# Mixture-of-experts stage of a two-layer decoder step: two 64-row experts per tile, in the order of their token counts, with token lists from products

## The chip, the cores and the metric

The kernel runs on one core of a Trainium2 chip. The metric is device time in microseconds (us) for one launch. TensorE (PE), VectorE (DVE), ScalarE (ACT), GpSimd (POOL) and SyncE (SP) run beside each other and wait for each other by semaphores; 16 DMA engines move data between HBM and the on-chip memory.

## The reference

Two layers, 512 prompt tokens and 8 sample tokens (520 together) of width 1024, all in float32. Layer 0 mixes tokens by an mLSTM, layer 1 by an attention over selected keys; both also attend to 256 memory tokens. Each layer ends in the hierarchical mixture of experts: every token chooses one of 4 groups, and in it 2 of 8 experts.

```python
g_prob = softmax(xf @ wg + bg); g_sel = argmax(g_prob); g_w = g_prob[g_sel]
e_logits = (xf @ we + be)[group g_sel]                  # 8 of 32
top_p, top_i = top_k(softmax(e_logits), 2); top_p /= sum(top_p)
gate = one_hot(g_sel) * (g_w * within)                  # 2 of 32 are not zero
for g in range(4):                                      # 8 experts of each group
    h = silu(xf @ w_gate) * (xf @ w_up)                 # 1024 -> 256
    out += (h * gate) @ w_down                          # 256 -> 1024
x = layer_norm(ALPHA * x + out)
```

In the attention of layer 1 a prompt query sees the 128 keys of highest index score among those before it; the logits are q.k, a bias by distance, and minus infinity elsewhere.

## The kernel before

**Layout.** Everything runs on one core, stage after stage, with `stage_end` as a barrier of four engines. Tokens lie in five tiles (four of 128, one of 8). A float32 product of 128 x 512 is one `T.matmul` in the code and two MATMUL instructions in the trace.

**Routing** (`dve_route`, from L1776). After the barrier DVE makes two one-hot arrays `oh1`, `oh2` of 32 experts for the five tiles. PE counts, by products with a triangle and with ones (L1038 to L1043), how many tokens of an expert stand ahead of each token. DVE works out for every token and choice a cell, that is tile and row; each expert has a tile of 128 rows, and what is over goes into up to 8 more tiles. POOL zeroes a list in HBM, scatters the token numbers into it with ten indirect DMAs (L2074), reads it back (L2077), and gathers the first tiles (L2093).

**Experts** (`pe_experts` and its fellows for ACT, DVE, POOL and SP). One step is one tile of 128 rows of one expert. PE multiplies the turned tokens with gate and up (L891, 8 products of 128 x 512), turns the next tile's tokens (L866), multiplies the last tile's hidden values with down (L878, 4 products), and turns the hidden values (L900). ACT and DVE copy what was turned, make `silu(gate) * up`, and copy the output. Weights are in four slots; SP loads 3 x 1 MiB for tile t + 4 when the down product of tile t is done (L2277), and stores the output tile to HBM (L2286). Steps run in groups of four, in a loop on the engines. Rows of a tile that no token fills are computed with token 0. At the end POOL gathers the two output rows of each token (L2107, ten indirect DMAs), and DVE weighs and adds them (L1948, L1950) ahead of the norm.

**Attention of layer 1** (`pe_dsa`, `dve_dsa`). 8 heads x 4 query tiles are 32 units of width 128, 256, 384 and 512. For a unit PE adds three products in a bank: q.k, the bias, and the identity times `MASK`. DVE takes the negative maximum of the bank (L1655), ACT the exponential (L1244), DVE scales (L1662), PE turns the result (L541), DVE copies it (L1374) and PE multiplies with the values (L758). Between the units PE multiplies sample tokens with pages of `cache_v`, in strips of 32 columns (L774); SP loads these pages one by one (L2207) when the strips before are used.

Of the kernel before, what the change touches and what calls it, by code (L numbers as in the profile page):

```python
# [35 lines left out]
GRP = 4  # L36
# [4 lines left out]
       ("iota", NE), ("e8", 64), ("e84", 32), ("seln", 4 * 128), ("hsel", 8), ("e64", 8), ("tokid", NT),  # L41
       ("iota8", 8), ("h32", 4), ("e32", 8), ("quad", 8), ("own4", 8), ("b4", 4), ("pmk", 32)]
# [11 lines left out]
def constants():  # L54
# [23 lines left out]
    put("tokid", 128.0 * np.arange(NT)[None] + p)  # L78
    put("iota8", np.tile(np.arange(8)[None], (128, 1)))
# [97 lines left out]
def build(nc, a, o, scratch):  # L177

    with ExitStack() as ctx:
# [156 lines left out]
        SC = {1: SC1, 2: SC2, 3: Region(mem, ct_at + 4 * TT, ct_at + 8 * TT).take(SEQ)}  # L336
        S_T = r1t
# [23 lines left out]
        WE = mo.take(GRP, 3, 2 * D)  # L361
# [4 lines left out]
        HT = mo.take(2, 128)  # L366
        OUT = mo.take(2, D)
# [5 lines left out]
        rt = {n: mo.take(NT, NE) for n in ("l2", "eq", "c", "oh1", "oh2", "l3", "both", "pos", "t")}  # L373
        rg = {n: mo.take(NT, NG) for n in ("e", "eq", "c", "oh")}
        rs = {n: mo.take(NT) for n in ("gm", "gw", "m1", "m2", "d", "e2", "w1", "mn", "g1", "g2")}
        cnt, over, incl, excl = mo.take(NE), mo.take(NE), mo.take(NE), mo.take(NE)
        et1, et2, et3 = mo.take(8, NE), mo.take(8, NE), mo.take(8)
        ngf = mo.take(2)
        r2 = {n: mo.take(2 * NT) for n in ("e", "p", "q", "ot", "t", "row", "cell")}
        ROWI = mo.take(2, NT, dtype=U32)  # L380
        CELLI = mo.take(2, NT, dtype=U32)
        TOKI = mo.take(NT, dtype=U32)
        ETI = mo.take(8, dtype=I32)
        NGI = mo.take(1, dtype=I32)
        LZ = mo.take(LW, dtype=U32)
        LST = mo.take(LW, dtype=U32)
        IDX = mo.take(GRP, dtype=U32)
# [20 lines left out]
        def stage_end(eng, name):  # L408
# [15 lines left out]
            "amax", "anorm", "lnvar", "lnstd", "lnscale", "lnx", "gained", "x_norm", "x1_out", "kix_in0", "kix_in1", "v_in0", "v_in1", "v_used", "own_ready", "kv_in0", "kv_in1", "kv_in2", "kv_in3",  # L424
            "kv_done", "wm_ready", "smask", "sqm", "lnew", "smax", "sexp", "snorm", "pnew", "pm8", "krow_out", "experts_out",
            "ohs_in", "router_in", "lnf_in", "router_lin", "router_exp", "e2_lin", "e2_exp", "route_ready",
            "table_ready", "zeroed", "scattered", "ids_in", "y_in0", "y_in1", "y_in2", "y_in3", "y_in4", "cells_ready")}
        moe = [{n: sem(f"{n}_{l}") for n in (
            "w_in0", "w_in1", "w_in2", "w_in3", "gathered0", "gathered1", "turned_a", "turned_b", "xe_a", "xe_b",
            "gu_done", "silu", "h_made", "h_turned", "ht_ready", "down_done", "out_a", "out_b", "put0", "put1",  # L430
            "picked")}
            for l in range(DEPTH)]

# [37 lines left out]
        VALUES_AT = {3 * b + 9: b for b in range(NB)}  # L471
        block = ctx.enter_context(nc.Block())
# [227 lines left out]
        def pe_dsa(pe):  # L700
# [32 lines left out]
            def logits(n):  # L733
                h, i = units[n]
                p0, w = (h % 2) * 64, (i + 1) * 128
                if i == 0:
                    pe.wait_ge(s["hk_in%d" % (h % 2)], 16 * (h // 2 + 1))
                if h == 0:
                    pe.wait_ge(s["mask_ready"], i + 1)
                x0 = 384 - i * 128  # L740
                product(pe, ("al", h, i), "act",
                        [(AQT[p0:p0 + 64, h // 2, i * 128:(i + 1) * 128], AKT[p0:p0 + 64, h // 2, 0:w]),
                         (C("flip"), HK[:, h % 2, x0:x0 + w]),
                         (ident, MASK[:, i, 0:w])], 128, w)
# [111 lines left out]
        def pe_experts(pe, l):  # L856


            m = moe[l]

            def turn_tokens(par, count):
                pe.wait_ge(m["gathered%d" % par], count)
                v = XE[:, par, :].rearrange("r (p k) -> r k p", k=KD)
                for half, name in ((0, "turned_a"), (1, "turned_b")):
                    for q in range(4):
                        mm_ = T.transpose(psum[:, 4 + half, q * 128:(q + 1) * 128], v[:, 4 * half + q, :], ident)  # L866
                    mm_.then_inc(m[name], 1)

            def down(j, t):

                pe.wait_ge(m["ht_ready"], t + 1)
                if not (isinstance(t, int) and t < 1):
                    pe.wait_ge(m["out_a"], t)
                    pe.wait_ge(m["out_b"], t)
                for half in range(2):
                    for q in range(2):
                        c0 = q * D + half * 512
                        mm_ = T.matmul(psum[:, 2 + half, :], HT[:, q, :], WE[:, j, 2, c0:c0 + 512],  # L878
                                       start=(q == 0), stop=(q == 1))
                mm_.then_inc(m["down_done"], 1)  # L880

            def step(g, j, first):
                t = 4 * g + j
                pe.wait_ge(m["w_in%d" % j], 48 * (g + 1))
                pe.wait_ge(m["xe_a"], t + 1)
                pe.wait_ge(m["xe_b"], t + 1)
                if not (first and j < 2):
                    pe.wait_ge(m["h_made"], t - 1)
                wv = WE[:, j, 0:2, :].rearrange("p m (k f) -> p k m f", k=KD)
                for k in range(KD):  # L890
                    mm_ = T.matmul(psum[:, j % 2, :].rearrange("p (m f) -> p m f", m=2), XET[:, j % 2, k, :],  # L891
                                   wv[:, k], start=(k == 0), stop=(k == KD - 1))
                mm_.then_inc(m["gu_done"], 1)
                turn_tokens((j + 1) % 2, 16 * (2 * g + (j + 1) // 2 + 1))
                if not (first and j == 0):
                    down((j - 1) % GRP, t - 1)
                pe.wait_ge(m["h_made"], t + 1)
# [5 lines left out]
            pe.wait_ge(s["table_ready"], l + 1)  # L903
            groups = pe.value_load(NGI[0:1, 0:1], min_val=0, max_val=(MTILES - NE) // GRP) + NE // GRP
            turn_tokens(0, 16)
            for j in range(GRP):
                step(0, j, True)
# [1501 lines left out]
```

## Time and profile before

| what | value |
|---|---|
| median of 3 runs | 2119.52 us (2119.0 to 2125.15) |
| the profiled execution | 2120.42 us |
| its span | 2118.7 us |
| granted TensorE clock, mean | 0.856 |
| PE busy | 1754.9 us (83%) |
| PE, expert lines L891, L878, L866, L900 | 456.9, 230.5, 71.3 and 25.1 us |
| DVE, ACT, POOL busy | 771.7, 326.4 and 290.9 us |
| DMA | 400.42 MB, mean 189 GB/s |

The span is time from the first to the last instruction. Busy shares are averages over stages; the two expert stages (about 480 to 906 us and 1640 to 2066 us of the span) are 40% of it. In the chain, time is put down to whatever was waited for last.

### The profile page before, as it was taken

What the parts mean: (1) busy time and instruction counts of PE and PEld (TensorE: products, weight loads), DVE (VectorE), ACT (ScalarE), POOL (GpSimd) and SP (SyncE); (2) the same over time, 40 slices, a digit from 0 to 9 for tenths busy, and PEclk for the clock granted to TensorE, in tenths of its full rate; (3) what the DMA queues carried; (4) which work ended last, traced back from release to release, by engine and by line L of the source; (5) the groups of instructions that cost most, each with busy time, mean ns of one, the idle gap of its engine ahead of it and who ended that gap; (6) DMA issues with size and microseconds to landing.
All of it is one profiled execution on the core that took longest, in us unless ns stands there. A gap on an engine that the chain in (4) does not pass through costs nothing. (4 is left out here: it accounts for less than half of the span.)

```text
span 2118.7 us, 17726 instructions
## 1 busy us (share of the span) xinstructions
PE 1754.9 (83%) x5764; PEld 933.6 (44%) x5764; DVE 771.7 (36%) x1529; ACT 326.4 (15%) x677; POOL 290.9 (14%) x354
## 2 busy tenths in 40 slices
PE   7999987882999999919978993598698299999990
PEld 4454753352444444416743461244335144444440
DVE  1330477133121111160645399733713311211216
ACT  1101242010111111120011230111111011111111
POOL 0111120022110010040000181000002210110105
PEclk9999966885999999959956895799787599999995
DMA  6131045016599999544354121055501669999953
GB/s 223 52 145 60 16 151 182 0 41 258 219 363 367 367 365 373 223 170 151 88 190 116 44 76 60 10 176 185 178 1 41 268 235 368 369 367 367 367 205 121
DMA packets 125728, 400.42 MB, mean 189 GB/s; under 512 B 27751, under 2 KB 31911, under 8 KB 101078
## 3 DMA queue, kind: packets, MB, share of 16 engines
q1 hardware_dynamic: 107678, 338.93, 45.0%
q0 software_dynamic: 17984, 60.69, 7.6%
q8 instruction: 33, 0.54, 0.1%
q14 instruction: 33, 0.27, 0.0%
HBM read 348.57 MB, written 51.06 MB: 189 GB/s over the span
## 5 line engine op out<-in xcount | busy, mean ns | idle before, releaser
L492 PE MATMUL psum<-mem 128*128 128x512 f32 (+12 forms) x2044 | 754.7, 523 | 48.0 <-DVE mem L1647 21.1
L492 PEld LDWEIGHTS psum<-mem 128*128 128x128 f32 (+7 forms) x2044 | 369.0, 196 | 388.1 <-issue 309.0
L891 PE MATMUL psum<-mem 128*128 128x512 f32 x1024 | 456.9, 598 | 2.4 <-DVE mem L1874 2.4
L891 PEld LDWEIGHTS psum<-mem 128*128 128x128 f32 x1024 | 190.2, 191 | 224.0 <-issue 224.0
L878 PE MATMUL psum<-mem 128*128 128x512 f32 x512 | 230.5, 592 | 2.3 <-DVE mem L1886 2.3
L1881 DVE TENSOR_TENSOR mem<-mem,psum 128x256 f32<-128x256 f32 x64 | 27.1, 423 | 423.1 <-ACT mem L1307 423.1
L878 PEld LDWEIGHTS psum<-mem 128*128 128x128 f32 x512 | 92.1, 190 | 94.9 <-issue 92.2
L541 PE MATMUL psum<-mem 128*128 128x128 f32 (+11 forms) x370 | 71.0, 329 | 73.3 <-DVE mem L1730 27.7
L1976 POOL TENSOR_TENSOR mem<-mem 128x1024 f32<-128x1024 f32 (+1 forms) x20 | 52.4, 2619 | 503.7 <-ACT mem L1264 503.7
L866 PE MATMUL psum<-mem 128*128 128x128 f32 x528 | 71.3, 279 | 58.8 <-DMA mem<-x,mem 58.8
L1070 ACT ACTIVATE mem<-psum 128x260 f32<-128x260 f32 (+9 forms) x131 | 58.6, 470 | 348.7 <-PE psum L492 245.7
L1870 DVE COPY mem<-psum 128x512 f32<-128x512 f32 x64 | 44.4, 693 | 182.4 <-PE psum L878 182.4
L866 PEld LDWEIGHTS psum<-mem 128*128 128x128 f32 x528 | 70.2, 192 | 89.9 <-DMA mem<-x,mem 59.0
L1374 DVE COPY mem<-psum 128x256 f32<-128x256 f32 (+7 forms) x90 | 40.9, 463 | 171.5 <-PE psum L492 157.2
L541 PEld LDWEIGHTS psum<-mem 128*128 128x128 f32 (+11 forms) x370 | 49.4, 156 | 116.2 <-DVE mem L1730 34.3
L2084 POOL COPY mem<-mem 128x1 uint32 (+1 forms) x68 | 12.6, 185 | 597.0 <-PE psum L866 592.5
L1307 ACT ACTIVATE mem<-psum 128x256 f32<-128x256 f32 x64 | 24.7, 386 | 423.4 <-PE psum L891 423.4
L485 PE MATMUL psum<-mem 128*128 128x128 f32 (+1 forms) x176 | 32.7, 349 | 66.1 <-DVE mem L1764 54.5
L1295 ACT ACTIVATE mem<-psum 128x512 f32<-128x512 f32 x64 | 38.4, 600 | 216.3 <-PE psum L878 216.3
L2093 POOL DMA_INDIRECT mem<-x,mem x66 | 63.9, 968 | 30.4 <-issue 23.7
L1566 DVE MAX8 mem<-mem 8x8 f32<-8x1025 f32 (+3 forms) x80 | 65.9, 823 | 2.6
L1567 DVE MATCH_REPLACE8 mem<-mem 8x1025 f32<-8x1025 f32 (+3 forms) x80 | 64.5, 806 | 0.0
(320 smaller groups left out, 1328.2 us busy)
## 6 DMA issues: line engine op xcount, KB each, us to landing
mem<-in_w_exp_gate SPq DMA_DIRECT2D x64, 1024.0 KB, 7.2
mem<-in_w_exp_up SPq DMA_DIRECT2D x64, 1024.0 KB, 9.6
mem<-in_w_exp_down SPq DMA_DIRECT2D x64, 1024.0 KB, 12.1
expert_out<-mem SPq DMA_DIRECT2D x64, 512.0 KB, 13.1
mem<-in_cache_k SPq DMA_DIRECT2D x64, 256.0 KB, 2.9
mem<-in_cache_v SPq DMA_DIRECT2D x64, 256.0 KB, 2.9
mem<-in_w_in_mlstm SPq DMA_DIRECT2D x5, 2048.0 KB, 8.5
mem<-in_w_in_dsa SPq DMA_DIRECT2D x5, 2048.0 KB, 9.1
```

What stands on the lines that cost most here:

```text
L492: mm_ = T.matmul(bank[:rows, at:at + ncol], lhs, rhs, start=(k == 0), stop=(k == len(terms) - 1))
L541: mm_ = T.transpose(bank[:n, at:at + p], src, ident[:p, :p])
L866: mm_ = T.transpose(psum[:, 4 + half, q * 128:(q + 1) * 128], v[:, 4 * half + q, :], ident)
L878: mm_ = T.matmul(psum[:, 2 + half, :], HT[:, q, :], WE[:, j, 2, c0:c0 + 512], start=(q == 0), stop=(q == 1))
L891: mm_ = T.matmul(psum[:, j % 2, :].rearrange("p (m f) -> p m f", m=2), XET[:, j % 2, k, :], wv[:, k], start=(k == 0), stop=(k == KD - 1))
L1070: ring.free(A.activation(dst, bank, func, scale=scale), key)
L1374: ring.free(V.tensor_copy(dst, bank), key)
L1566: seq(dve, "dve", V.max(m8[:src.shape[0]] if src.shape[0] == 128 else s8[:src.shape[0]], src))
L1567: seq(dve, "dve", V.match_replace(work, m8[:src.shape[0]] if src.shape[0] == 128 else s8[:src.shape[0]], src, TAKEN))
L1870: V.tensor_copy(OUT[:, (j - 1) % 2, 512:1024], psum[:, 3, :]).then_inc(m["out_b"], 1)
L1976: P.tensor_tensor(X[:n, i], X[:n, i], gb[:n, 0], ALU.mult).then_inc(s["gained"], 1)
L2093: P.indirect_dma_start(XE[:, j % 2, :], None, xd, bass.IndirectOffsetOnAxis(ap=IDX[:, j:j + 1], axis=0)).then_inc(m["gathered%d" % (j % 2) ...
```

## The change

**Order of experts.** Experts 0 to 3 come first, whatever their counts (their weights are on the way before routing is known). The other 28 are ranked by their number of tokens, on chip: PE multiplies `both` with ones for the counts, as a row and as a column (new bank `count`), DVE compares keys `64 * count + (31 - e)`, and PE makes the list `ETI` of experts in order of rank (bank `rank`). SP reads the expert of each load from it.

**Tiles.** `STEPS` lists 17 steps: experts of rank (0, 1) and (2, 3) as pairs, ranks 4, 5 and 6 alone with 128 rows, and twelve pairs from (7, 8) to (29, 30). In a pair an expert has 64 rows, and the strips `psum[0:64]` and `psum[64:128]` hold the two products. Rank 31 is the first turn of a loop that also takes tokens over the 64 or 128 rows of their expert, 128 rows a turn. In the loop nothing overlaps with the turn before, and one weight slot is used.

**Lists.** Ten products of one-hot arrays `LA` (row) and `LB` (tile, times token number) give the list of token numbers per tile in a bank. From it DVE makes `GETI`, rows to gather, and `PUTI`, rows of the scratch `y` to write; an empty row has an index out of bounds, and the indirect DMA leaves it out. The output of a tile is scattered by POOL by token and choice, so that SP can load both choices of each tile in order with one plain DMA for each of the five. HBM lists, the start-up stores of zeros to `y` and the scattered cells are gone.

**Loads.** Gate and up have a semaphore of their own and are loaded when the gate and up product is done; down, when the down product is.

**Attention.** The product with the identity is gone; DVE adds `MASK` to the bank with `tensor_tensor_reduce`, keeps the negated sum in `ML` and its minimum in `anm`; ACT reads `ML` instead of the bank.

```diff
-GRP = 4
+SLOTS = 4
+FULL = 3
+STEPS = [(0, 1), (2, 3)] + [(4 + f,) for f in range(FULL)] + [(q, q + 1) for q in range(4 + FULL, NE - 1, 2)]
...
+            def strips(slots):
+                n = 128 // len(slots)
+                return [(j, slice(n * i, n * (i + 1))) for i, j in enumerate(slots)]
+
+            def gate_up(par, slots):
+                wv = [WE[:, j, 0:2, :].rearrange("p m (k f) -> p k m f", k=KD) for j, _ in strips(slots)]
+                for k in range(KD):
+                    for w, (j, rows) in zip(wv, strips(slots)):
+                        mm_ = T.matmul(psum[rows, par, :].rearrange("p (m f) -> p m f", m=2), XET[:, par, k, rows],
+                                       w[:, k], start=(k == 0), stop=(k == KD - 1))
+                mm_.then_inc(m["gu_done"], 1)
...
+            with pe.Fori(0, loops) as g:
+                pe.wait_ge(m["w_gu%d" % LAST_SLOT], 32 * (g + LAST_USE))
...
+                gate_up(1, [LAST_SLOT])
+                turn_tokens(1, 16 * (g + (NS + 1) // 2 + 1))
...
+                turn_hidden()
...
+                down([LAST_SLOT])
...
-                         (C("flip"), HK[:, h % 2, x0:x0 + w]),
-                         (ident, MASK[:, i, 0:w])], 128, w)
+                         (C("flip"), HK[:, h % 2, x0:x0 + w])], 128, w)
...
+                    ins = V.tensor_tensor_reduce(ML[:, n % 2, 0:w], bank[:, 0:w], MASK[:, i, 0:w], -1.0, 3e38, ALU.add,
+                                                 ALU.min, anm[:, n:n + 1])
+                    ring.free(ins, ("al", h, i))
...
+            for t in range(NS):
+                if t + 2 <= NS:
+                    fetch(t % 2, GETI[:, t + 2:t + 3], t + 1)
+                put(t % 2, t, PUTI[:, t:t + 1])
...
+            for t in range(NS):
+                sp.wait_ge(m["gu_done"], t + 1)
+                for q in STEPS[t]:
+                    if q + SLOTS < NE:
+                        load_gate_up(q % SLOTS, expert(slice(q + SLOTS, q + SLOTS + 1)))
+                if t > 0:
+                    sp.wait_ge(m["down_done"], t)
+                    for q in STEPS[t - 1]:
+                        if q + SLOTS < NE:
+                            load_down(q % SLOTS, expert(slice(q + SLOTS, q + SLOTS + 1)))
```

On PE, in an expert step of layer 0, this stands in the kernel before (L866 and L900 turn tokens and hidden values, L891 is gate and up, L878 down):

```order
L891 MATMUL psum<-mem 128x512 x8
L866 MATMUL psum<-mem 128x128 x8
L900 MATMUL psum<-mem 128x128 x2
L891 MATMUL psum<-mem 128x512 x8
L866 MATMUL psum<-mem 128x128 x8
L878 MATMUL psum<-mem 128x512 x4
```

and this after, where L912 is gate and up, L921 down, L901 tokens and L928 hidden values:

```order
L912 MATMUL psum<-mem 64x512 x16
L901 MATMUL psum<-mem 128x128 x8
L928 MATMUL psum<-mem 128x128 x2
L912 MATMUL psum<-mem 64x512 x16
L901 MATMUL psum<-mem 128x128 x8
L921 MATMUL psum<-mem 64x512 x8
```

A step of a pair has 16 and 8 products with 64 output rows where a step before has 8 and 4 with 128; the transposes of a step are the same, and there are 18 steps instead of 32 where no expert is over its rows.

On POOL, between the routing barrier and the first tiles, before (`token_ids` is the list in HBM, `x_0` the tokens):

```order
L2067 MEMSET mem 128x44
L2069 DMA token_ids<-mem 128x44
L2074 DMA token_ids<-mem 5632x1 x10
L2077 DMA mem<-token_ids 128x44
L2080 TENSOR_LOAD mem
L2080 ISA x2
L2084 COPY mem<-mem 128x1 x2
L2093 DMA mem<-x_0,mem 128x1024
```

and after (`expert_out` is the scratch `y`):

```order
L2161 MEMSET mem 128x2048
L2168 DMA mem<-x_0,mem 128x1024 x3
L2177 DMA expert_out<-mem 5120x1024
L2168 DMA mem<-x_0,mem 128x1024
L2177 DMA expert_out<-mem 5120x1024
```

The list's DMAs are gone, and the stores of the outputs now stand between the gathers on POOL's queue instead of on SP's.

## Rows read from the trace of the kernel before

**Rows 1.** The page: busy time; TensorE clock and DMA in 40 slices.

```profile
PE 1754.9 (83%) x5764; PEld 933.6 (44%) x5764; DVE 771.7 (36%) x1529; ACT 326.4 (15%) x677; POOL 290.9 (14%) x354
...
PEclk9999966885999999959956895799787599999995
DMA  6131045016599999544354121055501669999953
```

**Rows 2.** Chain in time in layer 1's experts: start, us, what.

```profile
1897.28 6.88 PE psum L891 x16
1908.71 6.88 PE psum L891 x16
```

**Rows 3.** Timeline of one expert step: start, us, engine, line.

```profile
571.83 1.06 PE L866 MATMUL psum<-mem 128*128 128x128 f32 x8
...
572.73 3.60 PE L878 MATMUL psum<-mem 128*128 128x512 f32 x8
...
576.16 0.39 PE L900 MATMUL psum<-mem 128*128 128x128 f32 x2
...
576.39 7.04 PE L891 MATMUL psum<-mem 128*128 128x512 f32 x16
```

**Rows 4.** Stretches: PE, PEld, DVE, ACT, POOL busy, PEclk, DMA share, GB/s.

```profile
505.00:510.00 5.00, 0.00 (x0) 0.00 (x0) 4.72 (x15) 0.00 (x0) 3.84 (x4) 0.50 1.02 421
...
700.00:800.00 100.00, 100.00 (x294) 49.01 (x293) 18.08 (x34) 13.24 (x25) 9.76 (x17) 1.00 1.00 365
...
885.00:890.00 5.00, 5.00 (x15) 2.34 (x14) 1.02 (x2) 0.60 (x1) 0.00 (x0) 1.00 0.26 105
```

**Rows 5.** The page, DMA issues: count, KB each, us to landing.

```profile
mem<-in_w_exp_gate SPq DMA_DIRECT2D x64, 1024.0 KB, 7.2
...
mem<-in_w_exp_down SPq DMA_DIRECT2D x64, 1024.0 KB, 12.1
expert_out<-mem SPq DMA_DIRECT2D x64, 512.0 KB, 13.1
```

**Rows 6.** Timeline of layer 0, from the one-hots to the first expert product.

```profile
490.12 0.33 DVE L1811 TENSOR_TENSOR mem<-mem 128x160 f32<-128x160 f32 x1
...
495.65 2.48 PE L1043 MATMUL psum<-mem 128*128 128x32 f32 x10
...
504.78 0.17 DVE L1848 CAST mem<-mem 128x10 uint32<-128x10 f32 x1
...
519.65 0.61 POOL L2077 DMA_DIRECT2D mem<-token_ids  x1 [1.33 <-DMA token_ids<-mem]
...
523.24 1.02 POOL L2093 DMA_INDIRECT mem<-x,mem  x1 [0.32 <-issue]
...
530.20 10.05 PE L891 MATMUL psum<-mem 128*128 128x512 f32 x16 [0.88 <-DVE mem L1874]
```

**Rows 7.** Timeline of the end of layer 0's experts.

```profile
901.72 0.60 ACT L1295 ACTIVATE mem<-psum 128x512 f32<-128x512 f32 x1 [4.49 <-PE psum L878]
...
906.02 0.15 DVE L1941 COPY mem<-mem 128x1 f32<-128x1 f32 x1 [3.59 <-DMA expert_out<-mem]
...
913.12 1.29 DVE L1948 SCALAR_TENSOR_TENSOR mem<-mem 128x1024 f32<-128x1024 f32 x1 [6.95 <-DMA mem<-expert_out,mem]
```

**Rows 8.** Timeline: products in strips of 32 columns, in the attention.

```profile
1374.76 1.93 PE L774 MATMUL psum<-mem 128*32 128x512 f32 x16
```

**Rows 9.** Groups of instructions: count, busy us, mean ns, idle before.

```profile
L1764 DVE TENSOR_TENSOR mem<-mem 128x1024 f32<-128x1024 f32 (+1 forms) x20 | 24.4, 1221 | 10.2 <-POOL mem L1976 10.1
...
L1655 DVE TENSOR_REDUCE mem<-psum 128x1 f32<-128x128 f32 (+3 forms) x32 | 15.6, 491 | 44.7 <-PE psum L492 44.7
```

**Rows 10.** Attention units, PE's waits: us in total, times, longest.

```profile
PE psum L774 <- DMA mem<-in_cache_v: 9.9, 6, 3.5
```

**Rows 11.** SP's page loads for one round of strips, from the timeline.

```profile
1428.77 7.96 SPq L2207 DMA_DIRECT2D mem<-in_cache_v  x8
```

**Rows 12.** The stretch around the longest of these waits, columns as in Rows 4.

```profile
1400.00:1420.00 20.00, 16.27 (x64) 6.94 (x57) 7.47 (x19) 2.48 (x8) 0.00 (x0) 0.83 0.70 215
```

More of the change, by code:

```diff
@@ L877, in down, with turn_hidden @@
                         c0 = q * D + half * 512
-                        mm_ = T.matmul(psum[:, 2 + half, :], HT[:, q, :], WE[:, j, 2, c0:c0 + 512],
-                                       start=(q == 0), stop=(q == 1))
+                        for j, rows in strips(slots):
+                            mm_ = T.matmul(psum[rows, 2 + half, :], HT[:, q, rows], WE[:, j, 2, c0:c0 + 512],
+                                           start=(q == 0), stop=(q == 1))
                 mm_.then_inc(m["down_done"], 1)
[L882 to L897, printed above, removed]
+            def turn_hidden():
                 hv_ = HH.rearrange("s (p q) -> s q p", q=2)
@@ L1312, in act_experts @@
[L1312 to L1320 removed]
+                if free is not None:
+                    act.wait_ge(m["h_made"], free)
@@ L1322, in _ @@
+            loops = act.value_load(NGI[0:1, 0:1], min_val=1, max_val=LOOP_MAX)
+            with act.Fori(0, loops) as g:
+                hidden(1, g + NS, g + NS)
+                tokens(1, g + NS + 2)
+                put_half(1, g + NS, 16 * (g + NS // 2))
         @block.scalar
@@ new lines, in dve_route @@
+            bank = ring.full(dve, (l, "rank"))
+            V.tensor_copy(ETI[0:1, 0:NE], bank[0:1, NE:2 * NE]).then_inc(s["routed"], 1)
+            ring.free(V.tensor_copy(x["rank"], bank[:, 0:NE]), (l, "rank"))
+            ring.read(dve, (l, "rank"))
+            S(V.tensor_scalar(x["cap"], x["rank"], 4.0, None, ALU.is_ge))
+            S(V.scalar_tensor_tensor(x["cap"], x["rank"], float(3 + FULL), x["cap"], ALU.is_le, ALU.mult))
+            S(V.tensor_scalar(x["cap"], x["cap"], 64.0, 64.0, ALU.mult, ALU.add))
@@ L1896, in dve_experts @@
-            with dve.Fori(1, groups) as g:
-                for j in range(GRP):
-                    step(g, j, False)
-            put_half(groups, 0, False)
-            return groups
+            for t in range(NS):
+                hidden(t % 2, t, t if t else None)
+                tokens((t + 1) % 2, t + 2)
+                if t > 0:
+                    put_half((t - 1) % 2, t - 1, 16 * ((t - 3) // 2 + 1) if t >= 3 else None)
+                hidden_turned(t)
+                if t == 0:
+                    dve.wait_ge(s["x1_out"], 16 * NT * (l + 1))
+                if t < NT:
+                    n = TILES[t][1]
+                    V.tensor_scalar(X[:n, t], X[:n, t], ALPHA, None, ALU.mult)
@@ L2098, in pool_experts @@
[L2098 to L2109 removed]
+            yd = scratch["y"]
```

483 lines of the change are left out of this document (269 added, 214 removed).

## The prediction

> **What bounds the kernel now.** I read the page's slices first. In the expert stages (slices 10 to 17 and 32 to 39) the granted clock is 9 and the DMA share 9 [rows 1]: two resources are near full, and the chain must say which ends last. It is PE: every link is a gate and up product, one per 11.43 us (1908.71 − 1897.28), and nothing else stands in the chain there [rows 2]. The timeline of a step gives the same sum: 3.60 + 0.39 + 7.04 us and what the transposes add, 11.44 in all, 0.43 us for each MATMUL instruction of a product [rows 3]. So a stage is 32 × 11.44 = 366 us and more. DMA is just behind: 365 GB/s in 100 us is 4.18 MB per 11.44 us, that is 3.15 MB of weights, 0.52 of rows gathered and 0.52 of rows stored, with a share of 1.00 [rows 4]. The chain's links are of layer 1 and the timeline of layer 0, with the same period, so I cost one stage and take both alike.
>
> So faster PE work gains only until DMA is the bound, and the question is how fast the weights stream once PE doesn't hold them.
>
> **The rate.** Experts 0 to 3 are under way before routing ends, and 28 × 3.146 = 88.1 MB per layer come behind them. With PE idle the burst of the first weights ran at 421 GB/s with a share of 1.02 [rows 4]; with PE busy and rows moving between them it was 365, share 1.00. A stretch with one row store shows 105 GB/s at a share of 0.26, so 404 GB/s while it moves, or 1.3 us for 128 rows: 10 ns for each row of 4 KB [rows 4]. After, an expert's rows are few (1040 filled rows a layer where 33 tiles × 128 rows moved), so the mix is nearer to the burst; PE reads beside it, as in the slower stretch. I take 400 for the weights, with ends at 365 and 421.
>
> **Expert stage after, layer by layer.**
> *Start.* Routing has five more count products and a rank product, some 17 small DVE operations at 0.17 to 0.33 us, a few of 160 to 1280 columns that cost 0.35 to 1.5 by 128x1024 in 1.22 us [rows 9], and 10 list products at 0.25 us for each of 20 instructions, as L1043 takes 2.48 for ten [rows 6]. From the counts at 498.13, 2.5 us for products gives 500.6, DVE until 510.7, the lists until 515.7, the index arrays until 516.7. Gone are the scatters, the read back and POOL's list between 504.78 and 523.24. From the first gather to the first product it stays 6.96 us (523.24 to 530.20), so the first product begins at 523.6, 6.6 us earlier; it takes 10.05 at the low clock, as now, and ends at 533.7 [rows 6].
> *Stream.* Loads for later experts start behind it: 88.1 MB / 0.400 = 220.2 us, and 2 × 1040 × 0.010 = 20.8 for rows, with 0.5 to issue: 775.2. Two more until it lands: 777.2. A down product of the last pair (3.7): 780.9. Then expert rank 31 in the loop, where nothing overlaps: 7.04 + 1.05 for transposes + 1.2 for ACT and DVE (0.60 and as much [rows 7]) + 3.6 = 12.9, so 793.8. Copy, store and its landing: now 4.3 and 1.0 us from the last down product to the read at 906.02 [rows 7], so 799.1. Layer 1 ends **106.9 us** earlier (906.0 − 799.1).
> *Layer 0 has a second turn.* With the inputs of the reference one expert among 0 to 3 has 88 tokens in layer 0, 24 over its 64 rows; in layer 1 none is over. The turn asks for its weights when the turn before has let the slot go: 0.5 + 5.2 for the last matrix (of 7.2 and 12.1 us to land when queued [rows 5]; alone less) + 2 = 7.7, then 12.9, and 2.5 since PE has waited and its clock may be at the lower level for part: 23.1. Layer 0 saves **84**.
> *PE under it.* A pair costs PE 16 products of 64 rows for gate and up and 8 for down. In strips they cost the time of half as many if they run side by side. The only row on that: 16 instructions in strips of 32 take 1.93 us [rows 8], where one behind the other would be 16 × 0.43 = 6.9 and four abreast 1.72. So a pair is about 11.4 + 0.8 for four changes of strip width (0.2 each, from 1.93 − 1.72), 12.2 us; DMA needs 6.29 MB / 0.400 + its rows = 16.9. PE is hidden with 4.7 us to spare per pair, and waits for weights there, where it never did. The three single tiles of 128 rows are 11.44 of PE against 8.0 to 9 of DMA, but the loads queued ahead by then keep DMA busy; I cost them at nothing, and 3 × 2.7 = 8 us a layer if that cover fails. If PE's clock falls in its waits, as in a stretch around a wait in the attention (0.83 of full [rows 12]), part of a pair runs at 1.2 GHz and takes twice as long; 4.7 us of slack covers most of that.
>
> *Queues.* A put on POOL stands ahead of the next gather but one and waits for ACT's and DVE's copy; the gather behind it then has a whole step before it is needed. Nothing added. SP waits for gate and up, then down, by turns, so gate and up of an expert are asked for a down product earlier than now. Reading outputs back by SP's plain loads instead of ten indirect ones takes 6.95 us until the first sum [rows 7]; two plain loads of 512 KB are 2.5 at 404 GB/s and 2 to 3 to land, about 5.1: **−2 a layer, −4**.
>
> **Attention.** The product with the identity goes: two instructions, on average 320 columns, so 0.43 × 320/512 × 2 = 0.54 us, × 32 units = 17 us of PE. Not all of it arrives. DVE's reduce of a bank (0.49 us [rows 9]) becomes an addition with minimum that writes too, 0.5 to 0.7. And between units PE already waits 9.9 us for the pages of `cache_v`, six times, 3.5 the longest [rows 10]: a round of pages takes SP 7.96 us to issue [rows 11] and about 3 to land, against some 12.7 us between rounds. Taking PE work from between makes these waits longer. I take **−8**, between −3 (waits and DVE eat most) and −17. Start-up stores, earlier key loads and the constants' size lie under other work: 0, or 0.2 if not.
>
> **Sum.** 106.9 + 84 + 4 + 8 = 203. Against the profiled execution's 2120.4 that is 1917.4; the median of the runs is 0.9 below it, so 1917, 9.6% faster. What a measurement can tell from no change is about 0.3%.
>
> **Rivals.**
> *Stream at the old rate* (0.25). If 365 GB/s is what DMA gives while PE reads, pairs are DMA-bound at 6.29 MB / 0.367 = 17.1 + rows. Stream and rows then take 240.0 + 20.8, the stages end near 818.6 and 842.3: savings of 87.4 and 63.7, with 12 for the rest 163, so 1957. For it: a hundred microseconds at share 1.00 [rows 4]. Against it: that mix was a quarter small rows, and PE set its pace. The Trainium skill ("DMA: Bandwidth & Descriptors", section "Where 436 GB/s comes from") says that between HBM and SBUF the HBM side binds, at about 358 GB/s; that points to this rival and a little past it, 1969 by an estimate from that figure alone. The burst's 421 [rows 4] disagrees with it as a ceiling, which is why this rival isn't the forecast.
> *Stream at the burst's rate* (0.20). 420 GB/s: ends at 788.5 and 811.5, 24 − 2 us less in all: 1896. For it the burst, and the 404 of a row store [rows 4].
> *The strips don't run side by side* (0.07), the case on the slow side. With 64 columns a pair would cost twice its products: 14.1 + 7.2 + 1.1 + 0.8 = 23.2 us, above DMA's 16.9. Fourteen pairs at 23.2 and three singles at 11.44 are 359, and 6 more for the first pair at the low clock; from 523.6, with 12.9 and 5.3 for the last turn and the end, that is 907 in layer 1 and 23 more in layer 0. One us is lost in the one, 24 in the other, and 12 come from the rest: 2133, 0.6% slower. It decides from a pair of 22.7 us on (13 us less over 28 pairs is even). Rows 8 speak against it. Between them, at a factor of 1.5 (a pair 16.3 + changes, and clock losses on top), PE would be the bound in parts: about 1983 (0.04).
> *No turn over* (0.04). If the counts or the loop differ from what I worked out, layer 0 saves as layer 1: 1894. The change then does not use its loop twice.
> *The lists or the ranking cost more than I think* (0.04): POOL's and DVE's small operations on one register or index at a time could take 10 us a layer more, 1937.
>
> **How the numbers follow.** Forecast 1917, chance 0.36 for 1905 to 1930. The rivals have 0.25 (1957), 0.20 (1896), 0.07 (2133), 0.04 (1983), 0.04 (1894) and 0.04 (1937). The range takes in both rates with the bounds of attention (+5, −9) and the start (±5): 1896 − 9 − 5 and further to 1870 for both together with a shorter turn, and 1957 + 5 + 12 to 1982 for the singles uncovered. About 0.12 lies outside. Slower by over 0.3% is the strips' case but for 0.01 where it comes out even: 0.06; within 0.3%: 0.02, with 0.01 for what I haven't named; faster: 0.92.
>
> **What the profile after should show.** The strips: gate and up of a pair, 32 instructions, in 7.0 to 7.4 us, not 14. The stream: a share near 1.00 over the pairs with about 400 GB/s, period 16 to 17.5 us per pair, PE waiting for the weights 4 us each and its clock in places below 1. The first product near 524. The read of the outputs near 799 (plus 0 to 2) after layer 1's shift, near 822 in layer 0. A wait for cache_v above 10 us. I am wrong in the main step if the pairs' period is 11 to 13 us with PE never waiting (then DMA is faster than I hold), or above 20 with PE full; in the layer 0 step if no second turn of about 23 us stands there.

## The result, and the profile after

The changed kernel takes 1996.22 us (median of 4 runs, 1993.29 to 1999.6) against 2120.96 for the kernel before: the ratio is 0.941, with a 95% interval of 0.9385 to 0.9435. It is 125 us or 5.9% faster. The forecast was 1917, 9.6% faster, with a range that ended at 1982. The sign was right, the size was not, and 1996 lies outside.

The profiled execution took 1993.29 us, its span is 1991.2. Its page, busy time and slices, answers to [rows 1]:

```profile
PE 1523.9 (77%) x5522; PEld 773.5 (39%) x5522; DVE 721.4 (36%) x1467; ACT 284.9 (14%) x596; POOL 252.5 (13%) x265
...
PEclk9989975795689888858966797578769758988895
DMA  6121045104688998344264213026620168899933
```

PE has lost 231 us of work and the span only 127.5. In the expert stages the DMA digits are mostly 8 and 9, where nearly all were 9, and the clock digits are 8 and 9 too. Neither PE nor DMA is full all the time any more, so something else may set the pace.

The first question is where the time went. Each layer has two points that both traces show: its first gate and up product, and the moment when DVE has seen the layer's last output stored. Cut at these four points, the executions compare so, in us:

| stretch | before | forecast | after |
|---|---|---|---|
| start to layer 0's first expert product | 530.2 | 523.6 | 522.4 |
| layer 0's experts, first product to last output | 375.8 | 298.6 | 335.0 |
| from there to layer 1's first expert product | 784.9 | 768.3 | 773.6 |
| layer 1's experts | 375.1 | 275.5 | 310.8 |
| last output to the end | 52.7 | 50.7 | 49.5 |

The forecast's column is its own sum: 822.2 − 523.6 and 799.1 − 523.6 for the experts, 6.6 + 2 + 8 off 784.9. The miss is in the expert stages: 36 us in layer 0 and 35 in layer 1. What stood there is in the chain of waits of the kernel after, here from two of the twelve pairs (start, us, what; pieces of "issue" and queue overhead under 0.6 us left out):

```profile
653.57 9.05 DMA mem<-x,mem
...
662.67 1.97 PE psum L901 x8
664.64 5.49 PE psum L921 x16
...
670.15 0.70 DVE mem L1962
...
671.71 1.01 POOL expert_out L2177
...
673.02 8.74 DMA mem<-x,mem
```

In [rows 2] each link was a gate and up product. Here that product isn't in the chain at all. The chain is a ring: gather of a tile's tokens 9.05, turning them 1.97, down product 5.49, copy of the output 0.70, 0.85 until POOL starts, issue of the store on POOL 1.01, 0.30 more, and then the next gather. It goes round once in 19.4 us here (673.02 − 653.57), in 18.2 as a mean over ten pairs of layer 0. The chain has this form from the first down product on, the three single tiles included; its first gathers (start, us, what):

```profile
549.15 12.19 DMA mem<-x,mem
...
571.18 7.80 DMA mem<-x,mem
```

The list of waits says how long PE stands idle for it (us in total, times, longest):

```profile
PE psum L901 <- DMA mem<-x,mem: 130.9, 33, 7.9
```

PE turns tokens 39 times in the two layers and waits for them 33 times. The windows of the same stretch (columns as in [rows 4]) show DMA with something to spare, most of it at the start:

```profile
560.00:600.00 40.00, 33.44 (x100) 15.74 (x102) 7.39 (x14) 4.37 (x8) 4.04 (x4) 0.88 0.77 294
600.00:650.00 50.00, 38.20 (x158) 14.81 (x156) 5.79 (x11) 4.16 (x8) 6.06 (x6) 0.90 0.91 351
...
700.00:750.00 50.00, 41.73 (x174) 15.25 (x172) 6.05 (x12) 4.75 (x9) 6.08 (x6) 0.87 0.95 372
```

The shares of 0.91 and 0.95 leave two readings open: a late gather, or a DMA that is all but full and makes everything land late. The timeline shows the gather's place in one step (start, us, engine, line):

```profile
706.01 7.10 PE L912 MATMUL psum<-mem 128*64 128x512 f32 x32
...
706.39 1.42 SPq L2374 DMA_DIRECT2D mem<-in_w_exp_down  x2
...
707.25 1.01 POOL L2177 DMA_INDIRECT expert_out<-mem  x1 [15.16 <-DVE mem L1962]
...
708.57 1.02 POOL L2168 DMA_INDIRECT mem<-x,mem  x1 [0.30 <-issue]
...
717.54 1.97 PE L901 MATMUL psum<-mem 128*128 128x128 f32 x8 [4.44 <-DMA mem<-x,mem]
```

POOL had waited 15.16 us for the output to be copied, with the gather behind that wait, though the buffer for it had been free since the tokens before were turned. Once issued the gather has one gate and up product to land in, 7.10 us, of which 2.6 are gone already. It lands after 9.0. The strips do what was forecast, 32 instructions in 7.10 us.

### The profile page after: what moved, and what is told of

It is laid out like the page before. It is cut to its first block, busy times and chain, and to the rows that moved or that the text cites. A ratio compares the mean times of both kernels' runs of the same rounds, so it can differ in the third digit from the quotient of the medians.

```text
span 1991.2 us, 16644 instructions
## 1 busy us (share of the span) xinstructions
PE 1523.9 (77%) x5522; PEld 773.5 (39%) x5522; DVE 721.4 (36%) x1467; ACT 284.9 (14%) x596; POOL 252.5 (13%) x265
## 2 busy tenths in 40 slices
DMA packets 116369, 348.50 MB, mean 175 GB/s; under 512 B 31559, under 2 KB 35655, under 8 KB 91318
## 4 chain that ended last, share of the span: by engine, by line
PE 50%; DVE 19%; DMA 16%; SPq 5%; issue 5%; POOL 2%; ACT 2%; POOLq 0%; PEldq 0%; DVEq 0%; PEld 0%; ACTq 0%
PE psum L531 27%; DMA mem<-x,mem 13%; PE psum L921 8%; DVE mem L1635 4%; DVE mem L1634 3%; PE psum L901 3%; SPq L2267 3%; PE psum L912 3%; PE psum L580 2%; POOL expert_out L2177 2%; PE psum L1067 1%; DVE mem L1962 1%; DVE mem L2046 1%; SPq L2273 1%; PE psum L566 1%
## 5 line engine op out<-in xcount | busy, mean ns | idle before, releaser
L912 PE MATMUL psum<-mem 128*64 128x512 f32 (+1 forms) x1040 | 269.8, 607 | 11.2 <-DMA mem<-in_w_exp_up 8.4
L921 PE MATMUL psum<-mem 128*64 128x512 f32 (+1 forms) x520 | 170.2, 740 | 4.2 <-DVE mem L1976 4.2
L901 PE MATMUL psum<-mem 128*128 128x128 f32 x312 | 60.4, 354 | 130.9 <-DMA mem<-x,mem 130.9
L912 PEld LDWEIGHTS psum<-mem 128*64 128x64 f32 (+1 forms) x1040 | 90.6, 145 | 165.5 <-issue 162.6
L901 PEld LDWEIGHTS psum<-mem 128*128 128x128 f32 x312 | 48.9, 206 | 162.3 <-DMA mem<-x,mem 145.3
L1972 DVE TENSOR_TENSOR mem<-mem,psum 128x256 f32<-128x256 f32 x37 | 15.6, 423 | 264.3 <-ACT mem L1374 264.3
L2177 POOL DMA_INDIRECT expert_out<-mem x37 | 37.2, 1006 | 517.1 <-DVE mem L1962 515.5
L921 PEld LDWEIGHTS psum<-mem 128*64 128x64 f32 (+1 forms) x520 | 51.4, 179 | 99.5 <-issue 96.9
L1966 DVE COPY mem<-psum 128x512 f32<-128x512 f32 x39 | 27.0, 693 | 153.8 <-PE psum L901 153.8
L524 PE MATMUL psum<-mem 128*128 128x128 f32 (+1 forms) x176 | 32.5, 347 | 63.7 <-DVE mem L1838 52.7
L1962 DVE COPY mem<-psum 128x512 f32<-128x512 f32 x37 | 25.7, 693 | 147.1 <-PE psum L921 147.1
L1651 DVE TENSOR_TENSOR mem<-mem,psum 128x1024 f32<-128x1024 f32 x32 | 38.9, 1215 | 47.5 <-DMA mem<-in_cache_k 40.3
L524 PEld LDWEIGHTS psum<-mem 128*128 128x128 f32 (+1 forms) x176 | 28.3, 208 | 70.4 <-DVE mem L1838 58.1
```

The source lines that it names most:

```text
L524: mm_ = T.transpose(bank[:, j * n:j * n + n], v[:, 4 * half + j, :], ident[:n, :n])
L912: mm_ = T.matmul(psum[rows, par, :].rearrange("p (m f) -> p m f", m=2), XET[:, par, k, rows], w[:, k], start=(k == 0), stop=(k == KD - 1))
L921: mm_ = T.matmul(psum[rows, 2 + half, :], HT[:, q, rows], WE[:, j, 2, c0:c0 + 512], start=(q == 0), stop=(q == 1))
L2177: P.indirect_dma_start(yd, bass.IndirectOffsetOnAxis(ap=at, axis=0), OUT[:, par, :], None, bounds_check=2 * TT * (l + 1) - 1, oob_is_err=False
```

## Experiments

**The gather ahead of the store.** One edit on POOL:

```diff
             fetch(1, GETI[:, 1:2], None)
+            fetch(0, GETI[:, 2:3], 1)
+            fetch(1, GETI[:, 3:4], 2)
             for t in range(NS):
-                if t + 2 <= NS:
-                    fetch(t % 2, GETI[:, t + 2:t + 3], t + 1)
+                if t + 4 <= NS:
+                    fetch(t % 2, GETI[:, t + 4:t + 5], t + 3)
                 put(t % 2, t, PUTI[:, t:t + 1])
```

> The changed kernel with one edit on POOL: the gather of the tokens of step t + 4 is issued ahead of the store of step t's outputs, where the gather of t + 3 stood behind it. Theory (POOL's order): a gather that stands behind the store can only be issued when the down product is done, and has one gate and up product (7.1 us) to land in, where it takes about 9; PE's wait for tokens, 131 us in all, then falls under 20, the DMA share over the twelve pairs goes from 0.90 to 0.96 to 1.00, and the time from 1996 to between 1950 and 1965. Rival (DMA is full anyway): the wait for tokens falls as well, but comes back as a wait for weights, and the time stays at 1988 to 2000.

Measured: 1909.02 us, ratio 0.8984 (0.8968 to 0.9000), 87 us faster than the changed kernel. The theory's range was 1950 to 1965, so it had the direction right and the size too small. A second set of runs gave 1913.62, ratio 0.901 (0.8988 to 0.9032). The windows of its trace:

```profile
560.00:600.00 40.00, 39.86 (x154) 18.32 (x154) 8.73 (x16) 5.73 (x11) 6.07 (x6) 1.00 1.01 419
600.00:650.00 50.00, 41.41 (x186) 15.87 (x184) 6.42 (x12) 4.75 (x9) 7.06 (x7) 0.93 1.02 420
...
700.00:750.00 50.00, 40.80 (x182) 15.75 (x178) 7.44 (x14) 5.34 (x10) 5.99 (x6) 0.93 0.99 407
```

and its waits:

```profile
PE psum L912 <- issue: 55.5, 18, 5.2
...
PE psum L901 <- DMA mem<-x,mem: 13.3, 3, 6.5
```

The wait for tokens fell from 130.9 us to 13.3. PE now stands idle for 55.5 us ahead of gate and up products. The profile calls that wait "issue"; that it is for weights is read from the DMA, which runs at 420 GB/s with a share of 1.02 there. The rival (DMA is full anyway) is out: DMA moved 294 to 372 GB/s while the ring held it back and moves 407 to 420 without.

The timelines show where layer 0 gained, by the starts of its down products (start, us): the first and the fifth in the changed kernel, then the same two in fetch_first.

```profile
542.55 3.65 PE L921 MATMUL psum<-mem 128*64 128x512 f32 x16
...
608.15 3.60 PE L921 MATMUL psum<-mem 128*128 128x512 f32 x8
```

```profile
540.35 3.65 PE L921 MATMUL psum<-mem 128*64 128x512 f32 x16
...
587.08 3.60 PE L921 MATMUL psum<-mem 128*128 128x512 f32 x8
```

These four steps took 65.6 us and take 46.7: 19 of the 41 to 44 us that layer 0's experts gain are lost by the ring before the twelve pairs begin, the rest in them.

A smaller lead, one place on POOL and not two:

> The changed kernel with the gather one place earlier on POOL instead of two: it is issued one down product earlier, so it has a whole step (16 us or more) where it had 7.1. If lead is what counts, one place does nearly all: 1909 to 1925. If the full DMA makes a gather take over 16 us, about half of the gain is lost: 1950.

Measured: 1912.5 us, ratio 0.9012 (0.8993 to 0.9031), the same as fetch_first within the intervals. So one place is enough: what costs is the position behind that one store's wait.

**Why a gather took 9 us.** First a wait on SP ahead of the loads of the down weights:

> The changed kernel, but SP asks for the down weights only when the gather that POOL issues about then has landed. Theory that the landing (8.9 us from issue) is long because 2 MB of down weights stand in front of it: it lands in 3 to 5 us, PE's wait for tokens falls by 4 us a step, the DMA stands still for that time, and the two about cancel: 1980 to 2010. Rival (the gather is slow by itself, whatever is in front): it still takes 8 to 9 us, and the time rises by 4 us or more a step, to over 2080.

Measured: 1997.01 us, ratio 0.9395 (0.9375 to 0.9415). The wait named a gather that had always landed by then, so nothing was delayed and the run says nothing on the question, though its time lies in the range of the theory. It serves as a second look at the changed kernel, and as that it agrees to 1 us. With the wait on the gather that is under way:

```diff
                     sp.wait_ge(m["down_done"], t)
+                    if t + 2 <= NS:
+                        sp.wait_ge(m["gathered%d" % (t % 2)], 16 * ((t + 2) // 2 + 1))
                     for q in STEPS[t - 1]:
```

> The changed kernel, but SP asks for the down weights only when the gather of the next but one tile, which POOL issues at about that time, has landed (in down_late the wait named the gather before it, which had landed long before, so nothing was delayed there). If the gather takes 9 us because 2 MB of down weights stand in front of it, it lands in 3 to 5 us, PE waits 4 us less for tokens in each step, and the time falls by up to 60 to about 1940, less what the DMA then stands still: 1940 to 2000. If the gather is slow by itself, it still takes 8 to 9, the down weights come late, and the time rises above 2040.

Measured: 2035.99 us, ratio 0.9583 (0.9566 to 0.9601). Its timeline, one step (the two loads of down weights come at 706.94, behind the gather now; SP's four others stand ahead of it):

```profile
688.57 0.34 SPq L2370 DMA_DIRECT2D mem<-in_w_exp_gate  x1
...
690.59 0.83 SPq L2370 DMA_DIRECT2D mem<-in_w_exp_up  x1
...
695.68 1.02 POOL L2168 DMA_INDIRECT mem<-x,mem  x1 [0.31 <-issue]
...
706.19 1.97 PE L901 MATMUL psum<-mem 128*128 128x128 f32 x8 [5.96 <-DMA mem<-x,mem]
...
706.94 1.44 SPq L2374 DMA_DIRECT2D mem<-in_w_exp_down  x2
```

The gather took 10.5 us, and by the trace the down weights asked for before it had landed when it was issued. The kernel became 40 us slower, near what the second theory asked for (above 2040). But the edit also moved the four loads of gate and up, 4 MB, to 5 to 7 us ahead of the gather. So it tells only that down weights in front of the gather are not needed for it to be slow. That a gather isn't slow by itself is to be seen in the changed kernel, at the first tile of layer 0, where the DMA has little else to do (window and timeline):

```profile
514.00:519.50 5.50, 0.00 (x0) 0.00 (x0) 1.63 (x6) 0.00 (x0) 2.11 (x2) 0.50 0.34 100
```

```profile
515.01 1.10 POOL L2168 DMA_INDIRECT mem<-x,mem  x1 [32.97 <-DVE mem L1946]
...
519.55 1.94 PE L901 MATMUL psum<-mem 128*128 128x128 f32 x8 [6.50 <-DMA mem<-x,mem]
```

4.5 us there, 9.0 between the weights; from 600 to 780 us of this trace the gathers land 5.5 to 10.9 us after their issue, 8.8 in the median. Is it the loads queued in front of it? The pages of the profile speak against that. The first line is the changed kernel's, the second fetch_first's (the last number is us from issue to landing):

```profile
mem<-in_w_exp_down SPq DMA_DIRECT2D x65, 1024.0 KB, 8.0
```

```profile
mem<-in_w_exp_down SPq DMA_DIRECT2D x65, 1024.0 KB, 20.9
```

In fetch_first the loads stand far deeper in the queue, and yet its gathers of the pairs land after 7.9 to 9.4 us, 8.1 in the median. So a gather doesn't wait until the loads issued ahead of it are through. What slows it in the stream stays open; the next run shows how little of it is its own rows. For the kernel it matters that 7.1 us of cover, less 2.6, don't hold it.

**The rate of the stream, and the rows.** fetch_first with almost no rows moved:

> fetch_first with gathers and stores that move almost nothing (only index 0), so that tokens are zeros and outputs are not stored; the outputs' read takes other rows of the same size. It shows the rate of the weights alone beside a busy PE. The forecast's 400 GB/s gives 220 us for 88.1 MB from the end of the first gate and up product; the slower end of 365 gives 241, the burst's 421 gives 209.

Measured: 1873.22 us. The experts of layer 1 take 252.2 us where fetch_first takes 268.2. From the issue of the first load behind the first gate and up product to the landing of the last, the 88.1 MB take 220.7 us in layer 0 and 221.7 in layer 1. That is 399 and 397 GB/s: the forecast's 400, not 365 and not 421. In the first steps PE sets the pace (from 560 to 600 us it is busy all the time and DMA moves 363 GB/s); in windows of the pairs alone the rate is higher:

```profile
650.00:700.00 50.00, 43.17 (x194) 17.45 (x194) 7.54 (x14) 5.73 (x11) 7.09 (x7) 0.93 1.02 418
700.00:750.00 50.00, 41.72 (x192) 16.54 (x190) 7.44 (x14) 5.35 (x10) 4.99 (x5) 0.97 1.00 410
```

Its gathers, which bring almost no row, took this long from issue to landing within the stream (560 to 745 us), and in the quiet start of layer 0 (500 to 524 us):

```profile
DMA to landing us min/median/max: 7.3/7.5/9.1
```

```profile
DMA to landing us min/median/max: 2.2/2.4/3.6
```

So of the 8 to 9 us that a gather needs in the stream, some 5 come with the stream and only 1 or so with its rows.

And with a row gathered for every empty place as well, by one operation more on the index array (`GETI` is held at 519 or less):

> fetch_first, but the gathers fetch a row for every empty place too (token 519), so that 128 rows move where 104 of 128 or fewer did. In a layer 18 or 19 x 128 = 2304 to 2432 rows are read instead of 1040. The DMA is full in fetch_first, so by 10 ns a row it costs 13 us a layer: 1909 + 26 = 1935. If empty rows cost nothing: 1909.

Measured: 1934.67 us, ratio 0.9109 (0.9095 to 0.9123). Against the three sets of fetch_first and fetch_one (0.8984, 0.901, 0.9012) that is 21 to 27 us more, for 26 expected. But more rows moved than was expected: the page of the profile has 360.42 MB where fetch_first's has 348.50, and that is 2910 rows of 4 KB and not 2656, for the kernel issues 39 gathers. So a row costs 7 to 9 ns by the times of the kernels, not 10. By the traces it is less still: the expert stages take 301.3 and 277.0 us, 7 to 10 more than the three in layer 0 and 7 to 9 in layer 1, though this execution (1927.57) was the fastest of its four by 7 us. Its DMA window reads the same:

```profile
650.00:700.00 50.00, 40.46 (x172) 16.11 (x170) 6.42 (x12) 4.75 (x9) 6.09 (x6) 0.90 1.02 420
```

So full gathers don't lower the rate; they add bytes to a stream that runs at 420 GB/s either way. The 365 GB/s at a share of 1.00 in [rows 4] was therefore no ceiling of that mix of transfers as far as the gathers go; full stores were not tried. It was PE's pace: PE was busy for all of those 100 us, and a step moves 4.19 MB in 11.44 us. The Trainium skill ("DMA: Bandwidth & Descriptors", section "Where 436 GB/s comes from") has the HBM side bind at about 358 GB/s; these windows, 50 us long and beside a busy PE, disagree, with 420.

**The strips.** The loops over k and over a pair's two experts exchanged, so that the products of one expert come first:

```diff
-                for k in range(KD):
-                    for w, (j, rows) in zip(wv, strips(slots)):
+                for w, (j, rows) in zip(wv, strips(slots)):
+                    for k in range(KD):
```

> The changed kernel, but of a pair's gate and up products first the eight of one expert, then the eight of the other are issued, where they alternated. If it is the alternation that lets the two strips run side by side, 32 instructions take 14 us instead of 7.1, a pair 23 us or more, and the time is 2110 to 2150. If strips overlap in any order, nothing changes: 1990 to 2000.

Measured: 2025.78 us, ratio 0.9539 (0.9518 to 0.956). From its timeline:

```profile
681.35 12.30 PE L912 MATMUL psum<-mem 128*64 128x512 f32 x32
...
683.90 1.01 POOL L2168 DMA_INDIRECT mem<-x,mem  x1 [0.30 <-issue]
...
695.01 1.16 PE L901 MATMUL psum<-mem 128*128 128x128 f32 x8 [1.35 <-DMA mem<-x,mem]
```

The 32 instructions take 12.30 us, where 7.10 stood, so it is the alternation that makes strips run side by side. A little overlap is left. The starts in the trace are 0.43 us apart, but where the two strips meet, the last four instructions of the first and the first four of the second start in twos, 0.05 us apart. That saves 4 × 0.43 us of 32 × 0.43 = 13.8, and it is so in all 28 pairs.

The kernel lost only 30 us, not the 114 to 154 expected, for two reasons. The edit left the down products alternating (3.65 us for 16), so a pair's products came to 12.3 + 3.65 and not to 14 + 7. And the longer product covers the gather: PE's wait for tokens goes from about 4 us to 1, and the period over the ten pairs is 18.3 us, where it was 18.2. In these pairs the slower gate and up was free, since it lies under the gather; the 30 us are lost in the first steps of the two layers.

**The second turn.** fetch_first with one turn in both layers:

> fetch_first with the loop held at one turn in both layers, so that 24 tokens of one expert of layer 0 are left out; the outputs are read from other rows of the same size. The forecast put 23 us on the second turn, the trace of fetch_first shows about 25 between the two down products: 1885. If the stages behind it give back what is saved there (in turn_early the experts of layer 0 ended 9 us earlier and the kernel did not), the time is 1890 to 1895.

Measured: 1889.93 us, ratio 0.8901 (0.8883 to 0.8918), 19 to 24 us under the two sets of fetch_first; 23 were forecast. In the traces layer 0's experts take 266.7 us for 290.9 and 294.4. In the changed kernel the two down products of the loop stand 24.3 us apart (825.00 and 849.30), and PE waits 8.39 us of that for weights which SP asks for when the first turn's down product is done. Asking for gate and up earlier:

```diff
-                    sp.wait_ge(m["down_done"], g + NS)
                     e = expert(bass.ds(g + NE - 1, 1))
+                    sp.wait_ge(m["gu_done"], g + NS)
                     load_gate_up(LAST_SLOT, e)
+                    sp.wait_ge(m["down_done"], g + NS)
                     load_down(LAST_SLOT, e)
```

> fetch_first, and in the loop SP asks for gate and up weights of a second turn when the turn's gate and up product is done, not when its down product is. Only layer 0 has a second turn. Expected 5 to 8 us off the 24.5 of that turn: 1901 to 1904. If the wait for the weights is set by their landing among three loads, nothing is gained: 1909.

Measured: 1912.65 us, ratio 0.8999 (0.8986 to 0.9013). Its trace:

```profile
777.53 0.33 SPq L2372 DMA_DIRECT2D mem<-in_w_exp_gate  x1
...
784.89 7.12 PE L912 MATMUL psum<-mem 128*128 128x512 f32 x16 [0.81 <-DMA mem<-in_w_exp_up]
...
803.78 0.15 DVE L1999 COPY mem<-mem 128x1 f32<-128x1 f32 x1 [3.51 <-DMA expert_out<-mem]
```

The wait is 0.81 us where it was 8.4, and layer 0's experts end at 803.78 where they ended at 812.75 in the first execution of fetch_first and at 818.9 in the second. The whole kernel shows nothing of these 9 us, against 5 to 8 expected. From there to layer 1's first expert product this execution took 789.5 us. The stretch has the same code in the changed kernel, both executions of fetch_first, fetch_one, down_late, down_late2 and strips_apart, and there it took 773.6 to 781.2 us: 773.6 in the changed kernel, 781.2 in down_late, which does the same work, and 780.5 and 780.8 in fetch_first. So it varies by 8 us for no reason that was found, and turn_early's lies 8 above all of them. What was put on record for the second execution of fetch_first took a difference under 2 us between the two for a sign that the longer stretch is the edit's, and it is 0.3. But that the earlier end as such lengthens it is not borne out by one_turn: layer 0 ended there at 791.09, and the stretch took 781.8. Whether turn_early's gain was lost by chance or by the edit stays open.

**The attention.** The changed kernel with the identity's product put back:

> The changed kernel with the product of the identity and MASK back in every attention unit, ahead of DVE's addition of MASK (the mask is then added twice, which changes no weight that is not zero). It gives PE back 64 instructions and nothing else. The forecast took 8 us for them: 2004. If all 17 us of PE are on the path: 2013. If PE's waits for pages of cache_v and its clock take all of it, or PE is faster for being kept busy: 1990 to 1998.

Measured: 1996.37 us, ratio 0.9406 (0.9384 to 0.9429), for 0.941 in the changed kernel. And the kernel before with the attention edit alone:

> The kernel before with the attention edit alone: the identity's product is gone, DVE adds MASK and keeps the negated sum, ACT reads that. The forecast: 8 us faster, 2114. If the edit is worth nothing, as mask_product suggests for the product alone: 2119 to 2125. Its trace is read for the stretch from layer 0's outputs to layer 1's first gate and up product, 784.9 us in the kernel before, and for the granted clock in the attention.

Measured: 2124.47 us, ratio 0.9998 (0.9987 to 1.0009). The edit is worth nothing, within 3 us. The kernel before and this one in the same window of the trace:

```profile
1290.00:1562.00 272.00, 194.57 (x713) 92.27 (x712) 151.10 (x379) 44.66 (x125) 0.00 (x0) 0.77 0.34 107
```

```profile
1290.00:1562.00 272.00, 186.89 (x656) 84.81 (x656) 153.20 (x414) 45.75 (x125) 0.00 (x0) 0.73 0.35 107
```

PE has 57 instructions fewer in the window, yet only 8 us less of busy time, while the mean granted clock went from 0.77 to 0.73. The whole executions agree: the mean granted clock is 0.845 to 0.850 in the 11 of this kernel and 0.853 to 0.857 in the 15 of the kernel before beside them. It is 0.811 to 0.815 in the changed kernel and 0.816 to 0.821 with the product put back (mask_product). Then PE's wait for pages of `cache_v`:

```profile
PE psum L772 <- DMA mem<-in_cache_v: 14.5, 7, 3.5
```

It is 14.5 us in this run and 14.3 in the changed kernel, where [rows 10] has 9.9 and mask_product 10.9. So two things come and go with the edit: part of the rest runs at the lower level, 1.2 GHz, and PE waits longer for the page loads of [rows 11], which still take 8 us a round on SP. How much of the gain each took was not separated. DVE's new operation costs 492 ns, as the reduce did (491 in [rows 9]), so its length is not the cause:

```profile
L1728 DVE CUSTOM_DVE_ANT_0 mem<-psum,mem 128x128 f32<-128x128 f32 (+3 forms) x32 | 15.7, 492 | 33.5 <-PE psum L531 33.0 <-DVE mem L1715 0.2
```

**What is fastest.** fetch_first, at 1909 to 1914 us: 10% faster than the kernel before and 4.1 to 4.4% faster than the changed one.

## Why the prediction missed, step by step

**The step that failed** is in the part on queues: "the gather behind it then has a whole step before it is needed. Nothing added." The forecast saw that a store now stands ahead of the gather on POOL and that it waits for the output's copy. It did not put times beside this. The store of tile t can go when down product t is done; the gather behind it is of tile t + 3; and PE, right after down product t, has only one gate and up product (and two short transposes) ahead of turning that tile. That is 7.1 us less the copy and the store's issue (2.6), so 4.5, against a gather of 8 to 9. The rows had what was needed: PE's order shown ahead of the prediction, taken on by one step, has L928 and L912 between L921 and the next L901, and [rows 5] has transfers that land 7 to 13 us after they are issued in that stream. The right sum is the ring itself, in the means over the ten pairs: gather 8.7, turning 1.8, down product 4.8, copy 0.7, 0.85 until POOL starts and 1.3 for the store, 18.2 a pair where the forecast had 16.9. It closes over PE, DVE, POOL and DMA without any of them full. Twelve pairs make 16 us of a layer's miss. Most of the rest is in the first four steps, by the same ring (12.2 us for a gather there, then 7.8): the forecast had costed the single tiles at nothing because "the loads queued ahead by then keep DMA busy", and DMA's share was 0.77 there. That it is this and not another cause is what fetch_first shows: the edit of that order alone gives 83 to 87 us, more than the whole miss of 79.

**The clock made the ring longer.** PE waits 4 us for tokens in the mean. Behind the wait 8 transposes take up to 1.97 us where they take 1.16 in fetch_first, and the down product of a pair 3.65 to 5.8 us where it takes 3.65 there. These two are links of the ring, so about 2 of its 18.2 us come from the lower level of the clock. The forecast had this loss, but under DMA's slack. In fetch_first the wait stands ahead of gate and up, where DMA does cover it.

**The stream's term held, nearly.** Weights alone took 220.7 and 221.7 us in no_rows for 220.2 forecast. With their rows, issue and landing they took 240.6 and 238.4 us in fetch_first, against 243.5 forecast (777.2 − 533.7). The rows were costed a little too high: in no_rows 2080 fewer of them made layer 1's experts 16.0 us shorter, 7.7 ns a row for 10. So layer 1's experts take 268.2 and 269.8 us in the two executions of fetch_first against 275.5 forecast, and layer 0's 290.9 and 294.4 against 298.6. The forecast without its 8 us for attention is 1925, and fetch_first, the kernel without the ring, takes 1909 to 1914. The rival with the old rate (1957) is refuted: 365 GB/s was PE's pace. Its sum had used 367. The one with the burst's rate (1896, and 1904 without the 8 us) is nearer to fetch_first as a whole, 5 to 10 us below it where the forecast is 11 to 16 above. Its rate holds within windows of the pairs (407 to 420 GB/s) but not for the whole stream, so part of that is luck: the rows and the end of a stage were cheaper than both had them. As a forecast of the changed kernel none of the rivals named the ring.

**The attention was mis-sized:** −8 forecast, 0 measured (0.9998, and 1996.37 with the product back). The wait for pages grew from 9.9 to 14.3 us, as it said it would. The lower granted clock in this stretch, 0.73 for 0.77 in attention_only, it had not put in.

**The steps that held:** the first product at 522.4 us for 523.6 (519 to 525 in the executions of the other runs), and its 10.09 us for 10.05; gate and up of a pair in 7.10 us, and so no bound by PE, against the rival on the slow side; the second turn in layer 0 only, 24.3 us for 23.1, worth 19 to 24 in one_turn; the outputs' read 5.3 us until the first sum for 5.1. The slow rival's price for gate and up was too high: apart they took 12.3 us, not 14.1. Its 23.2 us for a pair was never run, since strips_apart, at 2025.8 us, left the down products side by side.

## What to carry to other kernels

When a change moves an instruction that waits onto a queue, write down for each instruction behind it the moment it could have gone, the moment it now goes, and the moment its result is needed, in microseconds; "a step ahead" is not a time. A resource that is busy 95% of the time may still be held back by a ring of waits through several engines, and the chain of waits shows such a ring by naming the same short sequence over and over, with no link of the engine that was the bound. And issue the loads whose buffers are already free before the stores that still wait.

## What the runs showed that was not expected

- A DMA share of 1.00 is not full speed. The kernel before showed 365 GB/s at 1.00, fetch_first 420 GB/s at 1.02 with weights, gathers and stores in one stream beside PE at work.
- Two strips of 64 columns run side by side where their instructions alternate: 32 instructions in 7.10 us, and 12.30 when the 16 of one strip precede the 16 of the other. Only the four next to the border on each side still overlapped.
- With 57 MATMULs taken out of a stretch in which PE waits often, its granted clock was 0.73 instead of 0.77, and the kernel became no faster.
- A gather of up to 128 rows of 4 KB lands in 4.5 us beside a quiet DMA and mostly in 8 to 11 us within a stream of 1 MiB loads. With almost no row it is 2.4 us and 7.5, and it does not get slower when far more loads are queued ahead of it.
